# A third row buffer for routed results, and the last two blocks' rows in the gather buffers

**Profiler page.** One profiled execution on the slowest core, in us unless ns is written; L12 is line 12 of the kernel. 1 busy time (PEld: TensorE's weight loads), 2 busy tenths in 40 slices (PEclk: granted clock), 3 DMA queues, 4 the chain that ended last, 5 costly groups with the idle time before them and its releaser, 6 DMA issues.

```text
span 1864.5 us, 30719 instructions
## 1 busy us (share of the span) xinstructions
PE 1707.2 (92%) x8566; PEld 1335.3 (72%) x8567; DVE 925.0 (50%) x1432; ACT 844.7 (45%) x956; POOL 771.6 (41%) x452
## 2 busy tenths in 40 slices
PE   5899999999899777999999989999999989999845
PEld 1667678888455665888877878888878768888631
DVE  6522310157578853564464455334644654465529
ACT  0521012251033422675575667445765765567622
POOL 4520000400003553475456656535665556546530
PEclk9899999999999888999999999999999989999878
DMA  9505531022542443599799899966998899889786
GB/s 350 182 12 177 168 121 37 26 91 71 201 178 97 154 135 123 215 321 295 225 294 305 262 301 335 290 174 195 327 323 247 274 303 322 260 258 301 247 257 268
DMA packets 104719, 406.50 MB, mean 218 GB/s; under 512 B 17836, under 2 KB 36393, under 8 KB 76512
## 3 DMA queue, kind: packets, MB, share of 16 engines
q1 hardware_dynamic: 64656, 288.82, 41.8%
q0 software_dynamic: 37424, 107.59, 23.7%
q10 hardware_dynamic: 2592, 9.44, 1.7%
HBM read 339.94 MB, written 84.72 MB: 228 GB/s over the span
## 4 chain that ended last, share of the span: by engine, by line
PE 61%; DMA 16%; DVE 7%; issue 6%; ACT 5%; POOL 2%; SPq 1%; ACTq 1%; POOLq 0%; DVEq 0%
PE ps L843 32%; PE ps L1917 11%; DMA arena<-hx_dram,arena 6%; PE ps L898 4%; PE ps L2058 4%; DMA raw<-w_exp_up 3%; DMA acc_dram<-arena 3%; PE ps L1865 2%; DMA wvs_raw<-w_in 2%; POOL d_split L582 1%; ACT gu_split L640 1%; ACT d_split L645 1%; PE ps L2048 1%; PE ps L1890 1%; PE ps L875 1%
## 5 line engine op out<-in xcount | busy, mean ns | idle before, releaser
L843 PE MATMUL ps<-gu_split,xT 128*128 (+1 forms) x2712 | 641.4, 392 | 5.8 <-issue 5.7
L843 PEld LDWEIGHTS ps<-gu_split,xT 128*128 128x128 f32 x2712 | 511.9, 189 | 116.7 <-issue 10.0
L843 PE MATMUL ps<-d_split,hTe 128*128 (+1 forms) x1356 | 358.0, 415 | 33.1 <-ACT arena L721 33.1
L582 POOL TENSOR_TENSOR d_split<-raw,d_split (+1 forms) x65 | 299.5, 4608 | 201.1 <-ACT d_split L645 200.4
L974 DVE TENSOR_TENSOR gu_split<-raw,gu_split (+1 forms) x130 | 294.3, 2305 | 127.7 <-ACT gu_split L640 123.7
L843 PEld LDWEIGHTS ps<-d_split,hTe 128*128 128x128 f32 x1356 | 259.5, 198 | 88.6 <-issue 36.7
L640 ACT ACTIVATE gu_split<-raw (+1 forms) x130 | 241.4, 1908 | 63.1 <-SPq L484 36.5
L601 POOL DMA_INDIRECT arena<-hx_dram,arena x108 | 137.9, 1277 | 191.2 <-DVE arena L1144 159.0
L1138 DVE TENSOR_TENSOR arena<-ps,arena 128x256 f32<-128x256 f32 x113 | 70.5, 624 | 284.0 <-ACT arena L727 282.9
L610 POOL DMA_INDIRECT acc_dram<-arena x104 | 170.0, 1635 | 86.3 <-DVE arena L1149 56.1
L1917 PE MATMUL ps<-hT_split,w_split 128*128 128x512 f32 (+1 forms) x816 | 192.3, 394 | 3.7 <-DVE w_split L1599 3.7
(11 more groups left out here) (287 smaller groups left out, 1437.7 us busy)
## 6 DMA issues: line engine op xcount, KB each, us to landing
raw<-w_exp_gate SPq DMA_DIRECT2D x64, 1024.0 KB
raw<-w_exp_up SPq DMA_DIRECT2D x64, 1024.0 KB
raw<-w_exp_down SPq DMA_DIRECT2D x64, 1024.0 KB
arena<-w_ada SPq DMA_DIRECT2D x16, 1024.0 KB, 4.9
arena<-x_dram SPq DMA_DIRECT2D x18, 512.0 KB, 11.4
arena<-acc_dram SPq DMA_DIRECT2D x18, 512.0 KB, 11.5
arena<-w_ada SPq DMA_DIRECT2D x4, 2048.0 KB, 27.5
w_raw<-w_in SPq DMA_DIRECT2D x16, 512.0 KB, 4.9
```

The costliest lines, as they stand in the source:

```text
L582: tt(d_split(q, 1), raw_d(q), d_split(q, 0).bitcast(F32), ALU.subtract).then_inc(d_low, 1)
L843: last = mm(dst, lhs(a, j), rhs(b, j), start=(t == 0), stop=(t == len(terms) - 1))
```

**Starting point.**

- median of 3 runs: 1850.44 us (1846.18 to 1853.41)
- the profiled execution: 1866.22 us, span 1864.5 us, mean granted TensorE clock 0.961
- TensorE matmul busy: 1707.2 us (92% of the span)
- TensorE idle from 850 to 1750 us, summed over nine windows of 100 us: 32.2 us
- VectorE, ScalarE, GpSimd busy: 925.0, 844.7, 771.6 us
- DMA moved: 406.50 MB, mean 218 GB/s
- the routed loop's down results leave by line 721: 104 evictions of 1109 ns
- scatters by line 610: 104, issue 1635 ns each
- first load of the accumulators after the last scatter: 1803.3 us

**Task.**

```python
_, idx = lax.top_k(masked, TOP_K)                      # 8 experts per token
w = w / jnp.sum(w, axis=-1, keepdims=True) * ROUTED_SCALE
# assignments sorted by expert, each expert padded to blocks of 128 rows
def expert_block(args):
    xb, e = args
    return (jax.nn.silu(xb @ p["w_exp_gate"][e]) * (xb @ p["w_exp_up"][e])) @ p["w_exp_down"][e]
y_assign = y_blocks.reshape(-1, d)[dest] * w_sorted[:, None]
routed = jax.ops.segment_sum(y_assign, tok, num_segments=t).astype(x.dtype)
return (routed + shared).reshape(bsz, n, d)
# then: x = layer_norm(DEEPNORM_ALPHA * x + g2 * moe(h, p), ln2_g, ln2_b)
```

**Modification.** There are three row buffers: two in the old place and one behind the gather buffers. The routed loop's body covers six blocks, so that each block's buffer is known when the program is built. ScalarE and VectorE wait for the scatter of the block that last used the buffer, three blocks earlier. The last two blocks evict into the gather buffers `xg`, and their indices have columns of their own. The table loads wait until the scatter of the last block but one is issued. In the last stage, the two accumulators of the second tile are summed on VectorE as those of the first already were; before, TensorE summed them.

```diff
-        assert X1 + 2 * D <= KD * T + KD * D and 4 * DW + 8 * P <= 9216
-        yb = carve(R2, 9216, 2, D)
+        assert X1 + 3 * D <= KD * T + KD * D and 4 * DW + 8 * P <= 9216
+        yb = [carve(R2, 9216, D), carve(R2, 9216 + D, D), carve(R1, X1 + 2 * D, D)]
...
-        gidx, sidx = table(2, I32), table(2, I32)
+        gidx, sidx = table(2, I32), table(5, I32)
...
-            for j in range(2):
-                step(NT + j, (NT + j) % 2, j)
+            for j in range(4):
+                step(NT + j, (NT + j) % 2, j, (4 - j) % 3)
             total = routed_blocks(eng)
-            with eng.Fori(0, -(-(PAIRS - 1) // 4)) as four:
-                with eng.If(8 * four + 2 < total):
-                    with eng.Fori(0, 4) as k:
-                        i = eng.snap(4 * four + k + 1)
+            with eng.Fori(0, -(-(PAIRS - 2) // 3)) as six:
+                with eng.If(6 * six + 4 < total):
+                    for k in range(3):
+                        i = eng.snap(3 * six + k + 2)
                         with eng.If(2 * i < total):
                             for u in range(2):
-                                step(NT + 2 * i + u, (NT + u) % 2, 2 * i + u)
+                                step(NT + 2 * i + u, (NT + u) % 2, 2 * i + u, -(2 * k + u) % 3)
...
             sp.wait_ge(d_low, NE - 1)
+            sp.wait_ge(moe_done, 1)
             for k, n in enumerate(("ln2_g", "ln2_b")):
...
-            sp.wait_ge(moe_done, 1)
+            sp.wait_ge(moe_done, 2)
...
             for u in range(2):
-                scatter(NT + last + u, (NT + u) % 2, last + u)
+                p = (NT + u) % 2
+                scatter(NT + last + u, p, last + u, 3 + u, xg[:, p, :])
+                if u == 0:
+                    pool.nop().then_inc(moe_done, 1)
...
-            def routed_out(b, p, j):
+            def routed_out(b, j, rows):
 
                 act.wait_ge(y_mm, b + 1)
-                act.wait_ge(ysh_out[p], 16 * len(range(p, NT, 2)))
-                act.wait_ge(y_out[p], landed_before(j, p))
-                act.wait_ge(lists_ready, 1)
...
-                    routed_out(b - 2, p, j - 2)
+                    if isinstance(j, int):
+                        for r in range(2 * (j - 2)):
+                            act.wait_ge(ysh_out[r], 16 * len(range(r, NT, 2)))
+                        act.wait_ge(lists_ready, 1)
+                    else:
+                        act.wait_ge(y_out[1 - p], landed_before(j - 3, 1 - p))
+                    routed_out(b - 2, j - 2, yb[q])
...
-                routed_out(NT + last + u, (NT + u) % 2, last + u)
+                p = (NT + u) % 2
+                act.wait_ge(xg_in[p], 8 * (last + 4 + u - (p + 1) % 2) + 16)
+                routed_out(NT + last + u, last + u, xg[:, p, :])
...
-            for i in range(1, NT):
+            for i in range(2, NT):
                 pe.wait_ge(fin_in[i], 48 if i < ST else 64)
...
-            def next_scatter(p, j):
-
-                dve.wait_ge(y_out[p], landed_before(j, p))
-                dve.tensor_copy(sidx[:, p:p + 1], tok_t[:, bass.ds(j, 1)]).then_inc(sidx_ready, 1)
+            def next_scatter(j, column):
+
+                dve.tensor_copy(sidx[:, column:column + 1], tok_t[:, bass.ds(j, 1)]).then_inc(sidx_ready, 1)
...
                 if not (isinstance(j, int) and j < 2):
-                    next_scatter(p, j - 2)
+                    if not isinstance(j, int):
+                        dve.wait_ge(y_out[1 - p], landed_before(j - 3, 1 - p))
+                    next_scatter(j - 2, q)
...
-                    if i == 0:
-                        dve.wait_ge(fin_in[0], 48)
+                    if i < 2:
+                        dve.wait_ge(fin_in[i], 48)
                         done(tt(x, x, y, ALU.add))
                     else:
-                        dve.wait_ge(sum_mm, i)
+                        dve.wait_ge(sum_mm, i - 1)
```

More of the change, by code:

```diff
@@ L602, in gather, with scatter @@
                     ap=gidx[:, p:p + 1], axis=0), bounds_check=T - 1, oob_is_err=False).then_inc(xg_in[p], 16)
-            def scatter(b, p, j):
+            def scatter(b, p, j, column, rows):
                 pool.wait_ge(y_ready, b + 1)
@@ L610, in scatter, with step @@
                 pool.indirect_dma_start(out=acc_dram[p], out_offset=bass.IndirectOffsetOnAxis(
-                    ap=sidx[:, p:p + 1], axis=0), in_=yb[:, p, :], in_offset=None, compute_op=ALU.add).then_inc(y_out[p], 16)
+                    ap=sidx[:, column:column + 1], axis=0), in_=rows, in_offset=None, compute_op=ALU.add).then_inc(y_out[p], 16)
             for j in range(4):
                 gather(NT + j, (NT + j) % 2, j)
-            def step(s, p, j):
+            def step(s, p, j, q):
                 gather(s + 4, p, j + 4)
@@ L622, in step @@
                 if not (isinstance(j, int) and j < 2):
-                    scatter(s - 2, p, j - 2)
+                    scatter(s - 2, p, j - 2, q, yb[q])
             last = routed_steps(pool, step)
             for u in range(2):
-                scatter(NT + last + u, (NT + u) % 2, last + u)
+                p = (NT + u) % 2
+                scatter(NT + last + u, p, last + u, 3 + u, xg[:, p, :])
+                if u == 0:
+                    pool.nop().then_inc(moe_done, 1)
             for p in range(2):
@@ L710, in shared_out @@
                     act.wait_ge(ysh_out[p], 16 * (b // 2))
-                a(yb[:, p, :].rearrange("p (h x) -> p h x", h=2), ps[:, 4:6, :], ACT.Copy).then_inc(y_ready, 1)
+                a(yb[p].rearrange("p (h x) -> p h x", h=2), ps[:, 4:6, :], ACT.Copy).then_inc(y_ready, 1)
                 act.wait_ge(y_ready, b + 1)
-                act.dma_start(acc_dram[0][tile(b), :], yb[:, p, :]).then_inc(ysh_out[p], 16)
-            def routed_out(b, p, j):
+                act.dma_start(acc_dram[0][tile(b), :], yb[p]).then_inc(ysh_out[p], 16)
+            def routed_out(b, j, rows):
                 act.wait_ge(y_mm, b + 1)
-                act.wait_ge(ysh_out[p], 16 * len(range(p, NT, 2)))
-                act.wait_ge(y_out[p], landed_before(j, p))
-                act.wait_ge(lists_ready, 1)
-                a(yb[:, p, :].rearrange("p (h x) -> p h x", h=2), ps[:, 4:6, :], ACT.Copy, scale=w_t[:, bass.ds(j, 1)])\
+                a(rows.rearrange("p (h x) -> p h x", h=2), ps[:, 4:6, :], ACT.Copy, scale=w_t[:, bass.ds(j, 1)])\
                  .then_inc(y_ready, 1)
@@ L766, in shared_step, with step @@
                     shared_out(b - 2, p)
-            def step(b, p, j):
+            def step(b, p, j, q):
                 silu(b, p)
@@ L953, in phase3_pe @@
                 down(NT + last + u, (NT + u) % 2, last + u)
-            for i in range(1, NT):
+            for i in range(2, NT):
                 pe.wait_ge(fin_in[i], 48 if i < ST else 64)
-                if i >= 3:
+                if i >= 4:
                     pe.wait_ge(sum_used, i - 1)
@@ L1229, in phase3_dve @@
             for u in range(2):
-                next_scatter((NT + u) % 2, last + u)
+                next_scatter(last + u, 3 + u)
             dve.wait_ge(row_ready, 16 * (8 + 3))
@@ L1238, in phase3_dve @@
                     r = k % 2
-                    if i == 0:
-                        dve.wait_ge(fin_in[0], 48)
+                    if i < 2:
+                        dve.wait_ge(fin_in[i], 48)
                         done(tt(x, x, y, ALU.add))
                     else:
-                        dve.wait_ge(sum_mm, i)
-                    total = two(x) if i == 0 else ps[:, 2 * (i % 2):2 * (i % 2) + 2, :]
+                        dve.wait_ge(sum_mm, i - 1)
+                    total = two(x) if i < 2 else ps[:, 2 * (i % 2):2 * (i % 2) + 2, :]
                     tt(two(x), total, two(g2_row[cond_of(i)]), ALU.mult).then_inc(sum_used, 1)
```

**Outcome.** The kernel needs nearly the same time, 0.27% less.

The changed kernel takes 1844.12 us (median of 17 runs, 1839.86 to 1849.87) where the kernel before takes 1850.44 us (17 runs, 1844.41 to 1856.68). The ratio is 0.9973 with a 95% interval of 0.9960 to 0.9986: faster by about 5 us (the medians differ by 6.3), about a third of the 18 us that were forecast.

What follows compares the result with a forecast made beforehand. TensorE was taken to set the routed loop's pace while inputs are there, its idle time partly from two row buffers, with DMA nearly full. 1850.4 - 13 - 4 - 1.7 = 1832; predicted 1833 us, 8 in 10 between 1822 and 1845.

Steps and rivals of the forecast that it cites:

- the gain in the loop: Routed loop: half of the about 26 us that TensorE waits there for evictions is gained, -13 us.
- A change within 0.5%: Whole kernel: the time stays within 0.5% of the kernel before, chance 0.19.
- The direction: Whole kernel: faster by over 0.5% with chance 0.76, slower with 0.05.
- That the eviction's wait for scatters goes away: ScalarE's eviction, 64.7 us of waits in 25 events: with a third buffer it waits for block j-3's scatter, one block later.
- That half of TensorE's 26 us of waiting for evictions in the loop would be gained: Routed loop: TensorE waits because evictions wait for scatters; a third buffer gains half of about 26 us, -13 us.
- That the other half would come back as waits for weights because the DMA engines are nearly full: Routed loop: the rest of the 26 us returns as waits for weights or gathered rows, DMA share being 0.91.
- That the end gains 4 us from the eviction's lost wait: Last blocks: the eviction loses its 5.96 us wait, but table loads (3 MB) delay the last two scatters; -4 us.
- That summing the second tile on VectorE gains 1.7 us: Last stage: removes a 2.92 us wait for TensorE and adds one 1.23 us VectorE pass, -1.7 us.

**Why the prediction was wrong.**

The forecast was 1833 us, about 18 us faster; the kernel came out at 1844.1 us, about 5 us faster. That is just inside the range that was given (1822 to 1845), but by luck: the gain in the loop, 13 us of the forecast, is absent. A change within 0.5%, which came, had been given a chance of 0.19. The direction and the removed wait were right.

*That the eviction's wait for scatters goes away* was right: ScalarE's eviction of the down result waited 64.7 us for earlier scatters to land, and with three buffers 1.8 us; VectorE's 37.4 us of waiting for the same landings left the list.

*That half of TensorE's 26 us of waiting for evictions in the loop would be gained* was the step that failed. It read two lines of the list of waits as one chain: the eviction waits for scatters, TensorE waits for the eviction. They were different blocks. In the loop of the kernel before, 23 evictions waited for scatters and TensorE waited for ten, and no eviction is in both groups. TensorE's wait in the loop went from 25.7 to 26.3 us. With the waits of two buffers put back into the new kernel it was 25.5 us against 27.2, with a loop of 1021.1 us against 1021.4. Where ScalarE had waited for scatters it had time to spare: most of it it now spends waiting for TensorE (54.3 us became 78.9 before the eviction, 178.6 became 198.8 before the activation of the gate).

The main cause of the small gain is that TensorE's waits for the eviction come from a ring of weight copies, in which the row buffers have no part. In blocks that bring a new expert, ScalarE copies the next gate and up weights (3.7 us), evicts the down result (1.1), copies the down weights (1.9), GpSimd splits them (4.6), and only then does SyncE, in its one queue, announce the next gate and up weights to ScalarE: with the short gaps 12.6 to 13.0 us for a block that costs TensorE 9.3. TensorE meets this as a late eviction, since the eviction stands behind the gate and up copy. The clearest sign is a pair of kernels with light weights, that is, 1.25 MB loaded per expert in place of 3 MB. With GpSimd's split halved, and nothing else changed, the spacing of the blocks fell from 12.6 to 10.4 us, TensorE's wait for evictions in the loop from 25.3 to 2.4 us, and the kernel from 1833.0 to 1790.0 us. With all bytes the halved split took the kernel from 1845.5 to 1818.6 us, but there only 8.1 us are waits for evictions; 9.6 us of waiting for gathered rows went as well. SyncE's link in the ring is read from the code and the timeline; no run changed it alone.

*That the other half would come back as waits for weights because the DMA engines are nearly full* named the right neighbour for a wrong reason. With light weights alone the spacing was still 12.6 us and TensorE's wait for evictions 25.3 us, and the kernel took 1833 us with either number of row buffers. What the bytes cost was the wait for gathered rows, 10.3 us that became 0.3. Only with the halved split as well did the loop come down from 1002.6 to 967.5 us. Traffic (a DMA share of 0.91 in the stretch that loses most) was a limit close behind the first, not the first: with the halved split the spacing is 11.7 us with all bytes and 10.4 with few.

The Trainium skill, Perfetto Trace Analysis, section Identifying Performance Opportunities, says that a gap which repeats on the engine that should be saturated can mean that buffers are too few, and in the same section to follow the semaphore that the gap waits for. Here the gap repeats in four blocks in a row, with two buffers (2.0 to 3.3 us from 1492 us on) and with three (0.5 to 3.7 us from 1475 us on); it is the second advice, followed from the eviction through ScalarE's queue to SyncE and GpSimd, that leads to the cause.

*That the end gains 4 us from the eviction's lost wait* is not borne out. Here the chain was real: behind the loop TensorE had waited 7.4 us for two evictions that had waited for scatters, and both waits are gone. Yet the first accumulator load came 32.8 us behind the loop's end, against 30.8 before, and with light weights 33.3 against 32.7. The last scatter still waits for the landing of the scatter two blocks earlier, since both add to the same accumulator: it waits 8.5 us, and the earlier scatter landed about 12 us after its issue, beside 3 MB of table loads. With the loads at their old place the median was 1843.8 us against 1845.5 for the same kernel with them late, a difference inside the noise.

*That summing the second tile on VectorE gains 1.7 us* held as far as single profiles show it: from the first accumulator load to the end 61.2 us became 59.7, and 59.4 to 59.6 in the five other kernels with this sum and all bytes; with light weights 61.0 became 60.5. No run changed it alone.

What of the 5 us is shown: putting back the waits of two buffers into the new kernel costs 4.4 us in the medians of twelve runs each, so most of the gain hangs on these waits. The loops are alike, and the one pair of profiles finds 2.9 us of it among the last blocks. Profiles of kernels with the same loop scatter by 3 us, so a more exact place stays open.

**What to carry to other kernels.**

Two waits in a list form a chain only if they happen in the same blocks (here none of TensorE's ten waits in the loop did): look up one instance of the costly wait in the timeline, and read what its releaser did just before, before a buffer is added. In a queue that is worked off in order, the thing waited for may not be late itself; here the eviction stood behind a weight copy that was. Where a stage repeats at a fixed spacing longer than its busiest engine needs, add up the links around it, cut one, and see whether the spacing falls by as much. Then look at the other waits too: a cut link can free more than the ring, as the gathered rows did here.

**What the runs showed of the hardware.**

Where TensorE's waits went, its busy time fell too. In the loop of the new kernel it waited for 37 us and was busy for 981.9 us at a mean granted clock of 0.98. With light weights and the halved split it waited for 3 us, and the same products took 964.4 us at a granted clock of 1.00, the level of 2.4 GHz. In the new kernel the twelve matmuls of a down product took 5.48 us behind a wait of 3.21 us (at 1475.96 us) and 2.99 us behind none (at 1755.58 us). So taking a wait away can be worth more than its length.

GpSimd's subtraction over 128x2048 elements took 4.60 us, and the half 2.40 us; VectorE's over 128x2048 took 2.30 us. The Trainium skill, GPSIMD Engine Reference, section 3.1, gives 4497 and 2293 ns for an addition of that size; the traces here agree within 3%.

An indirect scatter of 512 KB that adds into memory landed about 12 us after its issue when 3 MB of loads were issued right behind it (1766.99 to 1778.93 us in the kernel after; 1776.97 to 1788.82 us in the kernel before, beside the same loads); over the trace of before the median time to landing of the transfers to and from the accumulators was 8.8 us.
